# Paired map maxima, an unnormalised map difference, and inverse roots spread by column-times-identity products

## The edit

Three things are altered. In the second attention one VectorE reduction reads a pair of neighbouring PSUM banks and gives the negated maxima of both maps, where there were two. The first map is left unnormalised: the second map is multiplied by minus lambda times the ratio of the two row sums, and the first is added as it is; the following RMS norm takes the missing factor into account, since 1e-5 times the square of the first row sum is added to the head's mean square. And the inverse root reaches all partitions through four products per spread, each with one column of roots, repeated 128 times, as weights and the identity as moving data; the diagonal blocks on VectorE are gone, both in the norms and in the eight heads.

```diff
+    def spread_columns(b, first):
+        for tb in range(TB):
+            mm = e.matmul(bank[b][:, tb * P:(tb + 1) * P], every_column(m.stats[:, first + tb:first + tb + 1]), m.ident[:, :],
+                          start=tb == 0, stop=True, skip_group_check=True)
+        return mm
-    def spread_diagonal(st):
-        w.wait_ge(*after("diagonals", st))
+    def spread_inverse(st):
+        w.wait_ge(*after("r_col", st))
         bank_is_free(SPREAD)
-        e.matmul(bank[SPREAD][:, :], m.ones[:, :], m.tally[:, :], start=True, stop=True).then_inc(*mark("spread", st))
+        spread_columns(SPREAD, 208).then_inc(*mark("spread", st))
...
-                w.wait_ge(*after("head_diag", f))
+                w.wait_ge(*after("head_inv", f0))
                 bank_is_free(b)
-                e.matmul(bank[b][:, :], m.ones[:, :], (m.tally, m.scr[2])[f % 2][:, :],
-                         start=True, stop=True).then_inc(*mark("head_spread", f))
+                spread_columns(b, 128 + TB * f).then_inc(*mark("head_spread", f))
...
         e.reciprocal(r_col, r_col).then_inc(*mark("r_col", st))
-        w.wait_ge(*after("r_col", st))
-        for tb in range(TB):
-            d = e.tensor_scalar(m.tally[:, tb * P:(tb + 1) * P], m.ident[:, :], r_col[:, tb:tb + 1], None, ALU.mult)
-        d.then_inc(*mark("diagonals", st))
...
         def scores(g, i):
+            if st == "d":
+                n, b = 2 * g, score_banks[2 * (turn["s"] % 2)]
+                turn["s"] += 1
+                w.wait_ge(*after("scores", (st, g, i, 1)))
+                e.tensor_reduce(m.col_pair(n, 0, i), m.bank_pair(b, (i + 1) * P), AX_X, ALU.max,
+                                negate=True).then_inc(*mark("neg_max", (st, n, i), (st, n + 1, i)))
+                return
...
+        def ratio(g):
+            n = 2 * g
+            sums, other = m.col(n, 1, 0, TB), m.col(n + 1, 2, 0, TB)
+            w.wait_ge(*after("exp", (st, n + 1, 0)))
+            e.reciprocal(other, m.col(n + 1, 1, 0, TB)).then_inc(*mark("inv", (st, n)))
+            e.scalar_tensor_tensor(stats[:, 160 + TB * g:160 + TB * (g + 1)], sums, 1e-5, sums,
+                                   ALU.mult, ALU.mult).then_inc(*mark("eps_sums", g))
+            w.wait_ge(*after("inv", (st, n)))
+            w.wait_ge(*after("lam", 0))
+            e.scalar_tensor_tensor(other, other, stats[:, 205:206], sums, ALU.mult, ALU.mult).then_inc(*mark("inv", (st, n + 1)))
...
-                e.tensor_scalar(p1, p1, m.col(n + 1, 2, i), None, ALU.mult).then_inc(*mark("second_map", (st, n, i)))
-                w.wait_ge(*after("second_map", (st, n, i)))
-                e.scalar_tensor_tensor(p0, p0, m.col(n, 2, i), p1, ALU.mult, ALU.add).then_inc(*mark("normed", (st, n, i)))
+                e.scalar_tensor_tensor(p0, p1, m.col(n + 1, 2, i), p0, ALU.mult, ALU.add).then_inc(*mark("normed", (st, n, i)))
...
-            e.tensor_copy(stats[:, 128 + TB * n:128 + TB * (n + 1)], bank[b][:, 0:TB]).then_inc(*mark("head_sums", n))
+            w.wait_ge(*after("eps_sums", n))
+            e.scalar_tensor_tensor(stats[:, 128 + TB * n:128 + TB * (n + 1)], bank[b][:, 0:TB], 1.0 / P,
+                                   stats[:, 160 + TB * n:160 + TB * (n + 1)], ALU.mult, ALU.add).then_inc(*mark("head_sums", n))
...
-            w.wait_ge(*after("head_inv", f0))
-            head_diagonals(f0)
...
-                if f + 1 < f1:
-                    head_diagonals(f + 1)
```

More of the change, by code:

```diff
@@ L173, in __init__ @@
     def __init__(self, nc, banks):
-        self.bank = banks
+        self.banks = banks
+        self.bank = [banks[:, b * S:(b + 1) * S] for b in range(8)]
         base = -(-nc.sbuf_base // 64) * 64
@@ L242, in dil, with bank_pair, col_pair @@
         return self.masks[:, (6 + 3 * kind + part) * P:(7 + 3 * kind + part) * P]
+    def bank_pair(self, b, width):
+        return self.banks[:, b * S:(b + 2) * S].rearrange("p (c s) -> p c s", c=2)[:, :, 0:width]
+    def col_pair(self, m, what, i):
+        return self.stats[:, 16 * (m % 8):16 * (m % 8) + 32].rearrange("p (c k) -> p c k", c=2)[:, :, 4 * what + i]
     def col(self, m, what, i=0, n=1):
@@ L248 @@
 f32 = lambda ap: ap.bitcast(F32)
+every_column = lambda column: column.to_broadcast([P, P])
 table = lambda tables, name: tables[:, TABLES[name][0]:sum(TABLES[name])]
@@ L404, in flush_squares @@
         freed[SUMSQ] = ("root", st)
-    def spread_diagonal(st):
-        w.wait_ge(*after("diagonals", st))
+    def spread_columns(b, first):
[5 more added lines that the diff above has]
+        w.wait_ge(*after("r_col", st))
         bank_is_free(SPREAD)
-        e.matmul(bank[SPREAD][:, :], m.ones[:, :], m.tally[:, :], start=True, stop=True).then_inc(*mark("spread", st))
+        spread_columns(SPREAD, 208).then_inc(*mark("spread", st))
     def spread_for_products(st):
-        spread_diagonal(st)
+        spread_inverse(st)
         freed[SPREAD] = ("r_bc", st)
@@ L542, in pe_program @@
     keep_clock(9)
-    spread_diagonal("r0")
+    spread_inverse("r0")
     freed[SPREAD] = ("x_normed", ("r0", DT - 1))
@@ L791, in finish_heads @@
             w.wait_ge(*after("head_sums", f1 - 1))
-            e.activation(inv_head, inv_head, ACT.Sqrt, bias=m.eps[:, 1:2], scale=1.0 / P).then_inc(*mark("head_root", f0))
+            e.activation(inv_head, inv_head, ACT.Sqrt).then_inc(*mark("head_root", f0))
             yield
@@ L1094, in dve_program, with inverse_root @@
     walk = Panels(next_unit)
-    def diagonals(st):
+    def inverse_root(st):
         r_col = stats[:, 208:212]
@@ L1169, in inverse @@
                 e.reciprocal(m.col(n, 2, 0, TB), m.col(n, 1, 0, TB)).then_inc(*mark("inv", (st, n)))
[L1170 to L1174, removed]
         def normalise(g, i):
@@ L1275, in attention @@
         if st == "e":
-            rope("eq", q, HD ** -0.5, None, lambda: diagonals(st))
+            rope("eq", q, HD ** -0.5, None, lambda: inverse_root(st))
         else:
-            rope("dq", q, HD ** -0.5, lambda: diagonals(st), None)
+            rope("dq", q, HD ** -0.5, lambda: inverse_root(st), None)
         rope(st + "k", k, 1.0, None, None)
@@ L1291, in attention @@
             if what == "inverse":
-                inverse(g)
+                (inverse if st == "e" else ratio)(g)
             elif what == "normalise":
@@ L1341, in conv_ffn @@
         for panel in range(FT // 2):
-            for tiles in walk.fm(2, DT, 2 * panel, beside=None if panel else lambda: diagonals(st)):
+            for tiles in walk.fm(2, DT, 2 * panel, beside=None if panel else lambda: inverse_root(st)):
                 scaled("gate_in", tag, "g", st, tiles)
@@ L1379, in layer_norm @@
             e.tensor_tensor(squares[f][:, :], squares[f][:, :], squares[f + 1][:, :], ALU.add).then_inc(*mark("sq_dve", (st, f)))
-        diagonals(st)
+        inverse_root(st)
         w.wait_ge(*after("spread", st))
@@ L1557, in dve_program @@
         residual(f"dn{n}", "r0" if n else "d", FT, 1.0, None if n else "odd_norm")
-    diagonals("r0")
+    inverse_root("r0")
     w.wait_ge(*after("spread", "r0"))
@@ L1743, in build @@
     with ExitStack() as ctx:
-        m = Memory(nc, [ctx.enter_context(nc.psum_tensor(f"bank{i}", [P, S], F32)) for i in range(8)])
+        m = Memory(nc, ctx.enter_context(nc.psum_tensor("banks", [P, 8 * S], F32)))
         fl = Flows(lambda name: ctx.enter_context(nc.semaphore(name)))
```

## The program it belongs to

```python
def rms_norm(x, g, eps=NORM_EPS):
    y = xf * lax.rsqrt(jnp.mean(xf * xf, axis=-1, keepdims=True) + eps)
    return (y * g.astype(f32)).astype(x.dtype)

def diff_attention(q, k, v, lam):             # 8 heads, 2 maps each
...
        p = jax.nn.softmax(s, axis=-1)
        a = p[:, :, 0] - lam * p[:, :, 1]
        return jnp.einsum('bhqk,bhkd->bhqd', a.astype(v.dtype), v)

def diff_mixer(...):
...
    o = diff_attention(q, k, v, lam)
    o = rms_norm(o, subln, DIFF_EPS) * (1.0 - lambda_init)      # DIFF_EPS = 1e-5
```

## The kernel as it stood

| | us |
|---|---|
| median of 3 runs (3220.89 to 3228.54) | 3227.1 |
| the profiled execution's own time | 3220.64 |
| its span | 3218.8 |
| TensorE (PE) busy | 3166.4 (98%) |
| TensorE weight loads (PEld) busy, beside the products | 2529.3 (79%) |
| VectorE (DVE) busy | 1559.9 (48%) |
| ScalarE (ACT) busy | 1112.3 (35%) |

### Profiler output for the unedited kernel

How to read it: one execution, slowest core, us unless ns; L and a number is a source line. 1 busy time by engine, 2 the same in 40 slices (tenths; PEclk the granted TensorE clock), 3 DMA queues, 4 the chain that set the end, 5 groups by cost and what they waited for, 6 DMA issues and landing times.

```text
span 3218.8 us, 35712 instructions
## 1 busy us (share of the span) xinstructions
PE 3166.4 (98%) x14295; PEld 2529.3 (79%) x14295; DVE 1559.9 (48%) x2311; ACT 1112.3 (35%) x1711; POOL 93.4 (3%) x71
## 2 busy tenths in 40 slices
PE   8999999999899999999999999999999999999998
PEld 6758888887588888777888878887877888878886
DVE  5574775356857652554524443323554424443323
ACT  3253443223644432334323242222334323243222
POOL 1001000100010000000000100001000000100000
PEclk9999999999999999999999999999999999999999
DMA  5302233243022323412232323323412233223331
GB/s 184 114 8 79 95 102 95 95 131 105 2 91 92 104 93 98 131 53 79 73 98 92 98 72 93 102 93 98 118 53 66 85 98 92 92 74 97 97 96 57
DMA packets 86245, 289.42 MB, mean 90 GB/s; under 512 B 11272, under 2 KB 11288, under 8 KB 85824
## 3 DMA queue, kind: packets, MB, share of 16 engines
q1 hardware_dynamic: 83584, 278.96, 27.5%
q0 software_dynamic: 1344, 6.06, 0.5%
q10 hardware_dynamic: 1152, 2.10, 0.2%
HBM read 272.40 MB, written 2.10 MB: 85 GB/s over the span
## 4 chain that ended last, share of the span: by engine, by line
PE 94%; DVE 3%; ACT 1%; POOL 1%; DMA 0%; issue 0%; ACTq 0%; POOLq 0%; DVEq 0%
PE bank L345 77%; PE bank L372 8%; PE bank L616 2%; PE bank L388 1%; PE bank L394 1%; PE bank L437 1%; PE bank L595 1%; PE bank L449 1%; PE bank L461 1%; DVE stats L1161 1%; PE bank L432 1%; PE bank L642 0%; PE bank L668 0%; DMA x_resid<-x_fm 0%; DVE prob_d L1186 0%
## 5 line engine op out<-in xcount | busy, mean ns | idle before, releaser
L1085 DVE TENSOR_TENSOR w_lo<-w_raw,w_hi 128x1024 fp32r<-128x1024 f32 (+1 forms) x512 | 621.8, 1224 | 982.3 <-ACT w_hi L707 980.7
L707 ACT ACTIVATE w_hi<-w_raw 128x1024 fp32r<-128x1024 f32 (+1 forms) x512 | 527.3, 1041 | 917.9 <-PE bank L345 839.9
L345 PE MATMUL bank<-h_hi,w_hi 128*128 128x512 f32 x2432 | 756.3, 392 | 10.7 <-DVE h_lo L1117 10.7
L345 PE MATMUL bank<-h_lo,w_hi 128*128 128x512 f32 x2432 | 751.0, 390 | 0.0
L345 PE MATMUL bank<-h_hi,w_lo 128*128 128x512 f32 x2432 | 750.8, 390 | 0.0
L345 PEld LDWEIGHTS bank<-h_hi,w_hi 128*128 128x128 f32 x2432 | 456.8, 189 | 109.6 <-issue 16.2
L345 PEld LDWEIGHTS bank<-h_lo,w_hi 128*128 128x128 f32 x2432 | 458.1, 188 | 96.0
L345 PEld LDWEIGHTS bank<-h_hi,w_lo 128*128 128x128 f32 x2432 | 457.8, 188 | 95.5
L345 PE MATMUL bank<-hid_lo,w_hi 128*128 128x512 f32 x704 | 216.8, 389 | 0.0
L345 PE MATMUL bank<-hid_hi,w_hi 128*128 128x512 f32 x704 | 216.7, 389 | 0.0
L345 PE MATMUL bank<-hid_hi,w_lo 128*128 128x512 f32 x704 | 216.6, 389 | 0.0
(11 more groups left out here) (249 smaller groups left out, 3037.3 us busy)
## 6 DMA issues: line engine op xcount, KB each, us to landing
w_raw<-weights SPq DMA_DIRECT2D x496, 512.0 KB, 3.5
scratch<-scratch SPq DMA_DIRECT2D x128, 64.0 KB, 2.0
w_raw<-weights SPq DMA_DIRECT2D x16, 256.0 KB, 2.6
scratch<-scratch SPq DMA_DIRECT2D x32, 128.0 KB, 2.3
x_resid<-x_fm ACTq DMA_DIRECT2D x8, 256.0 KB, 10.6
decay<-tables POOLq DMA_DIRECT2D x2, 1024.0 KB, 6.4
y_fm<-x_resid SPq DMA_DIRECT2D x8, 256.0 KB, 2.2
rope<-tables POOLq DMA_DIRECT2D x2, 512.0 KB, 4.4
```

Source lines behind the costliest of these rows:

```text
L345: mm = e.matmul(bank[b][:, :], wt[:, k, j * P:(j + 1) * P], a[:, kt, :], start=kt == 0 and step == 0, stop=kt == k_tiles - 1 and step == 2)
L707: e.activation(m.w_hi[u % HL][:, 0:n], m.raw[u % RAW][:, 0:n], ACT.Copy).then_inc(*mark("w_hi", u))
L1085: e.tensor_tensor(m.w_lo[u % HL][:, 0:n], m.raw[u % RAW][:, 0:n], f32(m.w_hi[u % HL][:, 0:n]), ALU.subtract).then_inc(*mark("w_lo", u))
```

## Measured

Change in run time: -0.22%.

| | before | after |
|---|---|---|
| median, us (14 runs each) | 3225.48 (3220.21 to 3229.56) | 3219.01 (3216.06 to 3222.55) |
| the profiled execution's own time | 3220.64 | 3219.08 |
| its span | 3218.8 | 3217.2 |
| DVE busy | 1559.9 | 1533.8 |

The ratio is 0.9978, with a 95% interval of 0.9971 to 0.9985: the change makes the kernel 6.5 us faster (4.8 to 9.4 us). The two profiled executions differ by only 1.6 us. The one of before lies near the lower end of its runs, so a trace shows where time went in one execution, and the medians say how much the change is worth.

A forecast was written before the change was run, and what follows sets the result against it. The prediction took TensorE to bound the whole kernel, with gains only where it waits for VectorE. Gains of 8.3 us less 4.3 us for the new spreads gave 4 us less, 3223 us, range 3213 to 3231 us.

The forecast's parts named there:

- 8.3 us of gains: Whole kernel: 2 us in steady turns, 1.5 us in the first turn, 3 us in the tail, 1.8 us in two norms.
- 4.3 us of costs: 17 spreads, each 0.3 us longer and mostly on the path, cost 5 us, counted as 4.3 us for idle time.
- TensorE has little to give back in the steady turns: Second attention: VectorE gives up some 1.8 us per head, but TensorE has only 2.3 us to give back; 2 us counted.
- The filling turns gain 1.5 us: First turn of the second attention, before TensorE is filled: a gain of 1.5 us.
- A paired maximum is a small saving: Second attention: one paired maximum takes perhaps 0.1 us less than two single ones of 0.68 us.
- The tail gains 3 us: Second attention's tail: TensorE idles 8.4 of 45 us; diagonals and scalings leave the chain of roots, 3 us gained.
- Two norms lose a wait of 0.9 us each: Two norms where TensorE waits 3.0 us for diagonals: four blocks, about 0.9 us, leave each wait, 1.8 us together.
- Each new spread costs 0.3 us: Norms and heads: eight products at 0.19 us take 1.5 us, against 1.18 us for the old two matmuls.
- The forecast's way to a slower kernel: Spreads: repeated-column loads don't hide, 1.1 us more each, 19 us over 17, giving 3238 us; slower by over 0.3%: chance 0.11.

## Afterwards

### Why the prediction was right in the sum

The main cause first. The kernel is faster because VectorE no longer scales the second map in the second attention. There the eight heads pass through a pipeline of engines: two turns fill it, steady turns follow, and a tail empties it. Before, a steady turn of 8.54 us was a loop in which VectorE had 5.9 us, 1.1 us of them for this scaling. With the unnormalised difference as the only change the kernel took 3215.43 us against 3225.22 us, and the steady turn fell to 8.25 us, with TensorE alone on the chain of waits; no kernel without it had a turn under 8.54 us.

The pairing of the maxima takes a part back: the change without it took 3213.12 us instead of 3219.01 us. The cause of that loss was isolated too: with two single reductions, but the first map's exponential made to wait for both, the kernel took 3218.63 us (eleven runs against five, whose ranges overlap a little).

The forecast was a net gain of 4 us, the sum of 8.3 us of gains and 4.3 us of costs. The measured gain is 6.5 us (4.8 to 9.4 us). That the sum came near is in good part luck. The gains were put at 8.3 us, where the traces place 3.1 us in the second attention; the new spreads were to cost 4.3 us, where 17 of them at 0.03 us cost some 0.5 us (an estimate). These two errors nearly cancel. The granted clock, which by the estimate below carries some 2.7 us of the measured gain, had no term.

- **TensorE has little to give back in the steady turns, since it is nearly as full as VectorE: 2 us.** The mechanism was right, the size half of that. VectorE's busy time fell from 42.67 to 34.40 us of 45, and three steady turns gained only 0.9 us together; pairing or columns beside the difference changed nothing in the 8.25 us. This is now TensorE's own pace, as the chain there lies on TensorE alone.
- **The filling turns gain 1.5 us.** The trace of the whole change shows 0.7 us, the outcome of two larger terms. The difference alone brings 2.6 us there, and the pairing takes 1.9 us back. In each of the two, 0.95 us is the clock: the widest scores of the second turn took 2.08 us at a granted clock of 0.50, before and with the whole change, and 1.13 us at the full clock with the difference alone and in the change without the pairing.
- **A paired maximum is a small saving.** This step failed. It was costed by VectorE's busy time (1.23 us for two of 0.68 us that overlap, 1.28 us together), but a reduction on the way to an exponential is costed by when its first result is ready. In the first filling turn 1.15 us stood ahead of the exponential where 0.61 us stood without the pairing. By medians the pairing costs some 6 us (3219.01 against 3213.12 us, and 3221.65 against 3215.43 us with the diagonals kept); 2.3 and 1.6 us of that are visible in the second attention. As the only change, on the kernel before, it can't be told from the noise (3226.78 against 3225.22 us).
- **The tail gains 3 us, as diagonals and scalings leave the chain of roots.** Right in kind, too large: 1.6 us, at a granted clock of 0.90 in the tail against 0.95 before. At the same 0.95 the difference alone gained 1.9 us, and the change with the wait in place of the pairing 2.0 us. So the unnormalised difference carried most of it. The share of the diagonals stays open: between traces with the same clock their removal is worth 0.1, 0.8 or 1.7 us.
- **Two norms lose a wait of 0.9 us each.** The wait did shrink, from 3.0 to 1.2 us. It brought nothing that can be measured: with the column products in the nine norms alone the ratio was 1.0002 (0.9993 to 1.0011).
- **Each new spread costs 0.3 us, as eight short products at 0.19 us.** This step failed too. At the full clock a spread took 0.89 us instead of 0.86 us, and the eight in the heads 9.5 us instead of 9.0 us. The old price, 1.18 us, was the sum of two records that overlap. The new one was taken from the transposes, 14.9 us of busy time for 80, which stand in groups of one to four between other work; eight in a row took 0.11 us each. The new spread moves the same 1024 columns as the old one, and its six more loads did not show in the time. The forecast's way to a slower kernel, in which the loads don't hide and each product takes its whole 0.29 us, didn't occur.

What the traces don't place of the 6.5 us can be read from the runs' own spans and mean granted clocks. A span times one minus its clock estimates what the time at the lower clock took away (too much wherever TensorE was idle anyway). It is 35.8 us in the mean of 56 runs of the kernel before, made beside the experiments, and 33.1 us in 14 runs of the changed one, 2.7 us less. What is left, span times clock, fell by 3.6 us, from 3187.7 to 3184.1 us, near the 3.1 us in the traces. By the same estimate the loss by the pairing lies mostly in the clock: without the pairing 28.9 us are taken away and 3182.8 us are left (five runs), with the wait in its place 31.9 and 3184.5 us.

What stays open is where the runs lose or keep the clock, and why. One execution of each kernel is traced, and falls come where no edit can be the reason: from 165 to 180 us, before anything in which the two kernels differ, the clock was 0.89 in the trace without the pairing and 1.00 in the one with the wait in its place. The place of the gain of the column products in the heads stays open too, 2.6 us with an interval of 0.6 to 6 us when they were the only change.

### What to carry to other kernels

Before two reductions are merged, look at what waits for the first of them: the merged one hands out both results at its end, and on a loop through several engines that delay can cost more than the merge saves: here 0.54 us ahead of an exponential, for some 0.05 us less on VectorE. A VectorE that is full beside a full TensorE can be relieved by far more than the kernel will gain; the distance between equal instructions in successive turns shows what a turn gained, and the chain of waits in it what limits it now. And try the parts of a combined change one by one: here the fastest kernel, 3213.12 us, is the change without one of its three parts, though five runs each don't tell it from the unnormalised difference alone, 3215.43 us.

### What the runs showed of the hardware

A weight load of one f32 column, repeated 128 times, took no longer than a load of 128 columns of ones: 190 ns in the median, where the loads of the old spread took 191 ns.

The granted clock can fall in one execution and not in the next at a place where the program is nearly the same. (The clock is the number behind POOL's busy time.) In the norm between the two blocks the execution of after ran at 0.50 and 0.55, that of before at 1.00, behind the same single-column products (windows around the norm, after and then before):

```profile
1284.00:1287.00 3.00, 2.35 (x17) 2.26 (x17) 0.75 (x2) 2.51 (x3) 0.83 (x2) 0.82 0.93 281
1287.00:1290.00 3.00, 2.76 (x9) 1.34 (x11) 0.18 (x1) 0.26 (x1) 0.00 (x0) 0.50 0.89 325
1290.00:1293.00 3.00, 3.00 (x13) 2.26 (x12) 0.00 (x0) 0.00 (x0) 0.00 (x0) 0.55 0.23 98
```

```profile
1289.00:1292.00 3.00, 2.34 (x22) 2.26 (x22) 1.12 (x2) 2.42 (x3) 1.09 (x2) 1.00 0.79 257
1292.00:1295.00 3.00, 3.00 (x14) 1.41 (x14) 1.05 (x5) 0.35 (x2) 0.00 (x0) 1.00 0.97 363
```

From the second group of square sums to the next product with weights, 10.70 us passed after (1284.87 to 1295.57 us) and 7.36 us before (1290.24 to 1297.60 us). That is 3.3 us, half of what the whole change is worth, and in the wrong direction. So one pair of traces can hide a small gain, and medians of many runs have to carry the verdict.
